# Weaving part of the gated merge into the attention, and a third convolution chunk into the loading of x

## The diff under test

Three chunks instead of two run while x comes in, and each of their twelve weight chunks has a slot of its own; the seventh x tile is loaded only after eight weight chunks are there. The eighth chunk's convolution ends by step 11 of the attention; from there 1.6 merge events a step follow: for each of the eight chunks the four products of tile 1 and one joint event for the samples (M4). These share two banks. The merge of tiles 2 to 4 comes after the attention, in a second pass that fetches the w_g chunks again. The sigmoid becomes a tanh with the factor 0.5 put at the end. The copies of the old cache rows to the output move from the end of the attention into the Q events.

```diff
-PRE_J, Q_J = 2, 7
-ITEMS = [(0, 0), (0, 1), (1, 0), (1, 1)] + [(j, t) for t in range(2, 5) for j in range(PRE_J)]
+
+MITEMS = [(j, 1) for j in range(8)] + [(j, t) for j in range(8) for t in range(2, 5)]
+NM = len(MITEMS)
+CONV_END, M_RATE = 11, 1.6
+
+PRE_J, Q_J = 3, 7
+ITEMS = [(0, 0), (0, 1), (1, 0), (1, 1), (2, 0), (2, 1)] + [(j, t) for t in range(2, 5) for j in range(PRE_J)]
...
+NPRE = 4 * PRE_J
+
+
+def slot(ch):
+    return ch if ch < NPRE else (ch - NPRE) % RING
+
+
+def slot_use(ch):
+
+    return 1 if ch < NPRE else (ch - NPRE) // RING + (2 if slot(ch) < NPRE else 1)
+
+
+def slot_next(ch):
+
+    return ch + NPRE if ch < RING else None if ch < NPRE else ch + RING
...
+                plan += [("W", ch) for ch in range(4, 8)]
+            elif x == 5:
+                plan += [("W", ch) for ch in range(8, NPRE)]
...
+    def merge():
+        for m, (j, t) in enumerate(MITEMS):
+            for e in range(4):
+                yield "M", m, e
+            if m < 8:
+                yield "M4", j
...
+    conv_w = sum(1.0 if ITEMS[k][1] else 0.25 for k in range(K_Q, NB) for _ in range(4))
+    conv_rate = conv_w / (CONV_END + LEAD + 1)
+    room = 0.0
     for i in range(-LEAD, NS + 3):
+        room += conv_rate if i <= CONV_END else M_RATE
+        slot = []
+        while room > 0:
+            if i <= CONV_END:
+                ke = next(todo, None)
+                if ke is None:
+                    break
+                slot.append(("B",) + ke)
+                room -= 1.0 if ITEMS[ke[0]][1] else 0.25
+            else:
+                slot.append(next(todo_m))
+                room -= 1.0
...
+        for n, ev in enumerate(slot):
+            if n == (len(slot) + 1) // 2:
+                add("PV", i - 1)
+            if ev[0] == "B":
+                conv(*ev[1:])
+            else:
+                merged(ev)
...
+    for ev in todo_m:
+        if ev[0] == "M" and ev[2] == 0 and ("ALONE",) not in plan:
+            plan.append(("ALONE",))
+        merged(ev)
+        if ev == ("M", NM - 12, 0):
+            add("L", "wo")
+    plan += [("M", NM, 0), ("M", NM, 1)]
...
+        def merge_bank(*ev):
+
+            if ev in shared:
+                return bank((6, 5)[shared.index(ev) % 2])
+            return bank(2 * ev[2] + ev[1] % 2)
...
+                if i == 6:
+
+                    e.wait_ge(d_ring[7], 16)
...
+                if ev[0] == "Q" and NX <= ev[1] < NX + 2 * NSEQ:
+
+                    q = (ev[1] - NX) // 2
+                    new, old = ((nks_d, cache_k), (nvs_d, cache_v))[(ev[1] - NX) % 2]
+                    e.dma_start(out=new[q, 0:120, :], in_=old[q, 8:128, :]).then_inc(d_copy, 16)
...
+                elif ev[0] == "M4":
+                    j = ev[1]
+                    g = shared.index(ev)
+                    e.wait_ge(*consumed(*shared[g - 2]))
+                    for n, src in enumerate((xnT, xnT, qT, obT)):
+                        ty = (0, 2, 1, 3)[n]
+                        for k in range(8):
+                            ins = e.matmul(merge_bank(*ev)[:, n * 128:(n + 1) * 128],
+                                           lhsT=ring[slot(32 + 4 * j + ty)][:, k, :], rhs=src[:, k, 2048:2176],
+                                           start=(k == 0), stop=(k == 7))
+                    ins.then_inc(s_ms, 1)
...
+                elif ev[0] == "M" and ev[1] < NM:
+                    _, m, ty = ev
+                    j, t = MITEMS[m]
+                    c0 = TILES[t][0]
+                    ch = (32 if m < 8 else 64) + 4 * j + ty
+                    if t < 3:
+                        e.wait_ge(d_ring[slot(ch)], 16 * slot_use(ch))
+                    if ty == 1:
+                        e.wait_ge(s_gate, 2 + 8 * t)
+                    elif ty == 3:
+                        e.wait_ge(s_ob, ITEM[7, t] + 1)
+                    if ev in shared:
+                        g = shared.index(ev)
+                        if g >= 2:
+                            e.wait_ge(*consumed(*shared[g - 2]))
+                        else:
+                            e.wait_ge((s_g, s_y3)[g], NB)
...
+            def gate_a(m):
+
+                e.wait_ge(s_sa, m + 1)
+                e.wait_ge(s_pa, m + 1)
+                e.scalar_tensor_tensor(out=sga[m % 2][:], in0=sga[m % 2][:], scalar=1.0, in1=merge_bank("M", m, 1),
+                                       op0=ALU.add, op1=ALU.mult).then_inc(s_m1, 1)
...
+                elif ch < NPRE:
+                    e.wait_ge(s_xn, 4 if ch < 8 else 6)
+                src = wb_d[ch] if ch < 32 else wg_d[ch % 32]
```

More of the change, by code:

```diff
@@ L50 @@
 LEAD = 3
+LATE_W = (34, 35)
 RING = 8
+NPRE = 4 * PRE_J
[5 more added lines that the diff above has]
+    return ch + NPRE if ch < RING else None if ch < NPRE else ch + RING
 FA_SHARE = 11
@@ L83, in conv @@
         if k < NB and ITEMS[k][1] == 4:
-            due.append([2, ("W", 4 * ITEMS[k][0] + e + RING)])
+            new = slot_next(4 * ITEMS[k][0] + e)
+            if new is not None and new not in LATE_W:
+                due.append([2, ("W", new)])
     def steps():
@@ L95, in make_plan @@
     for t in range(2, 5):
-        k = ITEM[1, t - 1]
+        k = ITEM[PRE_J - 1, t - 1]
         for n, ke in enumerate(((k - 1, 2), (k - 1, 3), (k, 0), (k, 1))):
@@ L107, in make_plan @@
             if x == 3:
-                plan += [("W", ch) for ch in range(4, RING)]
+                plan += [("W", ch) for ch in range(4, 8)]
+            elif x == 5:
+                plan += [("W", ch) for ch in range(8, NPRE)]
             if x in (10, 14):
@@ L129, in make_plan, with merged @@
             t += 1
-    done, rest = 0.0, 4 * (NB - K_Q)
-    for i in range(-LEAD, NS + 3):
+    def merge():
[4 more added lines that the diff above has]
+                yield "M4", j
+    def merged(ev):
+        add(*ev)
+        if ev[0] == "M4":
+            for e in range(4):
+                due.append([1 + e, ("W", slot_next(32 + 4 * ev[1] + e))])
+        elif ev[1] >= 8 and MITEMS[ev[1]][1] == 4 and MITEMS[ev[1]][0] < 6:
+            due.append([2, ("W", slot_next(64 + 4 * MITEMS[ev[1]][0] + ev[2]))])
+    todo_m = merge()
+    conv_w = sum(1.0 if ITEMS[k][1] else 0.25 for k in range(K_Q, NB) for _ in range(4))
+    conv_rate = conv_w / (CONV_END + LEAD + 1)
+    room = 0.0
+    for i in range(-LEAD, NS + 3):
+        room += conv_rate if i <= CONV_END else M_RATE
[10 more added lines that the diff above has]
+                room -= 1.0
         add("S0", i)
@@ L135, in make_plan @@
         add("FB", i)
[L136 to L147, removed]
+        for n, ev in enumerate(slot):
[5 more added lines that the diff above has]
+                merged(ev)
+        if len(slot) < 2:
+            add("PV", i - 1)
+        if i == 5:
+            plan.extend([("W", ch) for ch in LATE_W])
+        if i == CONV_END:
+            for ke in todo:
+                conv(*ke)
+    for ev in todo_m:
[5 more added lines that the diff above has]
+    plan += [("M", NM, 0), ("M", NM, 1)]
     for d in due:
         plan.append(d[1])
-    plan += [("W", ch) for ch in range(32 + RING, 64)]
     return plan
@@ L200, in build_program @@
     plan = make_plan()
+    M_ALONE = next(ev[1] for ev in plan[plan.index(("ALONE",)):] if ev[0] == "M")
+    shared = [ev for ev in plan[:plan.index(("ALONE",))] if ev[0] in ("M", "M4")]
     with contextlib.ExitStack() as st:
@@ L244, in build_program @@
         ring = [sb("ring%d" % i, 129216 + 2048 * i, [128, 8, 128], BF16) for i in range(RING)]
-        xbuf = [sb("xbuf%d" % i, 80384 + 4096 * i, [128, D]) for i in range(4)]
-        xnb = [sb("xnb%d" % i, 96768 + 2048 * i, [128, D], BF16) for i in range(2)]
-        nwb = sb("nwb", 100864, [128, D])
+        ring += [sb("ring%d" % (RING + i), R2 + 29696 + 2048 * i, [128, 8, 128], BF16) for i in range(NPRE - RING)]
+        xbuf = [sb("xbuf%d" % i, 84736 + 4096 * i, [128, D]) for i in range(4)]
+        xnb = [sb("xnb%d" % i, 101120 + 2048 * i, [128, D], BF16) for i in range(2)]
+        nwb = sb("nwb", R2 + 37888, [128, D])
         cbuf = sb("cbuf", R1, [128, 520])
@@ L271, in build_program @@
         za = [sb("za%d" % i, R2 + (32896, 16384)[i], [128, 8, 256]) for i in range(2)]
-        za_s = sb("za_s", 102144 if K_Q < NB else 129216 + 6 * 2048, [128, 8, 128])
+        za_s = sb("za_s", 129216 + 2048 * slot(LATE_W[0]), [128, 8, 128])
         PT = [sb("PT%d" % i, R2 + 41088 + 4096 * i, [128, 2, 2, 512], BF16) for i in range(2)]
@@ L277, in build_program @@
         onb = [sb("onb%d" % i, R2 + 51328 + 1024 * i, [128, 4, 128], BF16) for i in range(2)]
[L279 to L286, removed]
+        mix_s = sb("mix_s", R1 + 8192, [128, 8, 128], BF16)
+        mix_0 = sb("mix_0", R1, [128, 8, 512], BF16)
+        mix_1 = sb("mix_1", R2, [128, 8, 1536], BF16)
+        sga = [sb("sga%d" % i, R2 + 26624 + 2048 * i, [128, 512]) for i in range(2)]
+        sgb = [sb("sgb%d" % i, (R2 + 30720, R1 + 10240)[i], [128, 512]) for i in range(2)]
```

(183 more changed lines are left out.)

3 lines of the change are left out of this document (removed).

## What the kernel has to compute

```python
xn = _rms_norm(h, norm_w)
p = jnp.einsum('ntd,de->nte', xn, w_in)          # d 1024, e 8704
q, k, v, z_a, b, c, hc, z_b, g_a, g_b = jnp.split(p, _split_points(), axis=-1)
q = _rope(_rms_norm(q, q_norm_w), pos); k = _rope(_rms_norm(k, k_norm_w), pos)
o_a = attend(q, k, v, sinks)                     # window 128, 16 heads, 4 kv heads
u_ext = jnp.concatenate([conv_prefix, c * hc], axis=1)
o_b = b * _causal_conv(u_ext, conv_w)            # width 3
br_a = jnp.einsum('nte,ed->ntd', o_a * jax.nn.silu(z_a), w_proj_a)
br_b = jnp.einsum('nte,ed->ntd', o_b * jax.nn.silu(z_b), w_proj_b)
mixed = jax.nn.sigmoid(g_a) * br_a + jax.nn.sigmoid(g_b) * br_b
return h + jnp.einsum('ntd,de->nte', mixed, w_out)
```

## Baseline

| | before |
| --- | --- |
| time, median of 3 | 831.46 us (831.08 to 831.52) |
| profiled execution, its own time | 832.25 us |
| its span, slowest core | 831.2 us |
| TensorE busy | 759.5 us (91%) |
| VectorE busy | 501.5 us (60%) |
| ScalarE busy | 316.8 us (38%) |
| GpSimd busy | 77.5 us (9%) |
| DMA, mean | 86 GB/s |

### One profiled run, no edit

The page is one execution under the profiler, slowest core; times in us unless marked ns, Lnnn a source line. Parts: engine busy times, 40 slices in busy tenths (PEclk is TensorE's granted clock), DMA queues, the critical chain, the costliest instruction groups (busy, mean ns, idle before and its releaser), DMA issues.

```text
span 831.2 us, 15033 instructions; the slowest of 8 cores (821.5 to 831.2 us)
## 1 busy us (share of the span) xinstructions
PE 759.5 (91%) x4804; PEld 387.1 (47%) x4804; DVE 501.5 (60%) x831; ACT 316.8 (38%) x638; POOL 77.5 (9%) x161
## 2 busy tenths in 40 slices
PE   1689999999899998989999996599999999999998
PEld 1444444444444444456555554345454554554443
DVE  1456577899989999847988888323332232333343
ACT  3566454454344443456656656111111111111000
POOL 2312244010101000100000000000110110000000
PEclk9999999999999999989999998699999999999999
DMA  8836641161718123951111241695330330200983
GB/s 198 206 113 169 109 80 31 31 121 26 77 28 125 30 36 70 140 91 28 28 31 28 43 66 35 116 184 144 52 43 9 51 52 10 43 1 1 355 286 143
DMA packets 67084, 71.25 MB, mean 86 GB/s; under 512 B 46656, under 2 KB 47296, under 8 KB 66304
## 3 DMA queue, kind: packets, MB, share of 16 engines
q0 software_dynamic: 13360, 26.93, 21.2%
q1 hardware_dynamic: 53648, 43.37, 19.8%
HBM read 77.00 MB, written 13.51 MB: 109 GB/s over the span
## 4 chain that ended last, share of the span: by engine, by line
PE 67%; DVE 16%; issue 7%; DMA 5%; ACT 3%; DVEq 1%; SPq 0%; POOL 0%; ACTq 0%; POOLq 0%
PE p_pair L579 29%; PE p_pair L463 18%; PE p_pair L592 7%; PE p_pair L480 7%; DVE s_PT L772 3%; DMA s_qT<-s_qb 3%; PE p_pair L523 3%; DVE s_tCS L965 2%; DMA s_xbuf<-xin 2%; DVE s_qb L985 1%; DVE s_qr L950 1%; PE p_pair L553 1%; DVE s_qT L864 1%; PE p_pair L504 1%; DVE s_ybuf L792 1%
## 5 line engine op out<-in xcount | busy, mean ns | idle before, releaser
L463 PE MATMUL p_pair<-s_xnT,s_ring 128*128 128x512 bf16 (+2 forms) x1280 | 259.2, 356 | 10.4 <-DVE s_gbuf L801 4.0
L463 PEld LDWEIGHTS p_pair<-s_xnT,s_ring 128*128 128x128 bf16 x1280 | 116.9, 100 | 133.6 <-issue 21.7
L579 PE MATMUL p_pair<-s_xnT,s_ring 128*128 128x512 bf16 (+1 forms) x640 | 131.8, 350 | 5.4 <-DVE s_qT L864 5.4
L480 PE MATMUL p_pair<-s_wqkv,s_xnT 128*128 128x512 bf16 x416 | 98.3, 380 | 0.0
L579 PEld LDWEIGHTS p_pair<-s_xnT,s_ring 128*128 128x128 bf16 x640 | 58.7, 99 | 65.8 <-issue 5.8
L722 ACT ACTIVATE s_PT<-p_pair 128x1024 bf16<-128x1024 f32 x66 | 67.5, 1023 | 39.7 <-PE p_pair L504 35.7
L1027 DVE TENSOR_TENSOR s_m<-s_sgb,p_pair 128x512 f32<-128x512 f32 (+1 forms) x40 | 24.3, 608 | 88.9 <-PE p_pair L579 88.2
L523 PE MATMUL p_pair<-s_xnT,s_wza 128*128 128x256 bf16 (+1 forms) x576 | 72.4, 272 | 0.9 <-DVE s_za L881 0.3
L1024 DVE TENSOR_TENSOR s_m<-s_sga,p_pair 128x512 f32<-128x512 f32 (+1 forms) x40 | 24.3, 607 | 73.6 <-PE p_pair L579 73.6
L579 PE MATMUL p_pair<-s_qT,s_ring 128*128 128x512 bf16 (+1 forms) x320 | 65.8, 349 | 0.0
L579 PE MATMUL p_pair<-s_obT,s_ring 128*128 128x512 bf16 (+1 forms) x320 | 65.8, 349 | 0.0
(11 more groups left out here) (100 smaller groups left out, 843.6 us busy)
## 6 DMA issues: line engine op xcount, KB each, us to landing
s_xbuf<-xin SPq DMA_DIRECT2D x18, 512.0 KB, 6.7
s_xo<-xin SPq DMA_DIRECT2D x17, 512.0 KB, 8.6
y<-s_xo SPq DMA_DIRECT2D x34, 256.0 KB, 3.7
s_ring<-w_b POOLq DMA_DIRECT2D x32, 256.0 KB, 5.4
s_ring<-w_g POOLq DMA_DIRECT2D x32, 256.0 KB, 4.7
s_wqkv<-w_qkv POOLq DMA_DIRECT2D x6, 512.0 KB, 7.2
s_wza<-w_za POOLq DMA_DIRECT2D x8, 256.0 KB, 6.0
s_wo<-w_o POOLq DMA_DIRECT2D x2, 1024.0 KB, 31.0
```

The costliest lines, as they stand in the source:

```text
L463: ins = e.matmul(o, lhsT=ring[ch % RING][:, kk, :], rhs=xnT[:, kk, c0:c0 + width], start=(kk == 0), stop=(kk == 7))
L480: ins = e.matmul(bank(Q_BANK[t % 4]), lhsT=xnT[:, k, ucol(u)], rhs=wqkv[w % 2][:, k, :], start=(k == 0), stop=(k == 7))
L579: ins = e.matmul(o, lhsT=ring[ch % RING][:, k, :], rhs=src[:, k, c0:c0 + w], start=(k == 0), stop=(k == 7))
```

## Measured

Change in run time: -0.43%.

The changed kernel takes 827.55 us (median of 6; the lowest 827.01) against 831.49 us for the kernel before in the same rounds: ratio 0.9957, 95% interval 0.9946 to 0.9969. It is faster, but by 3.9 us and not by 20. The profiled execution took 829.32 us with a span of 828.0 us.

What follows compares the result with a forecast made beforehand. TensorE was taken to bound the kernel nearly everywhere, leaving its idle time to save. The terms summed as 831.5 - 18.6 - 2.5 - 4 + 5 = 811 us, 8 times in 10 between 799 and 823.

Steps and rivals of the forecast that it cites:

- the term for the start: Between 20 and 70 us, TensorE idle 11.8 us: a third convolution chunk fills some of this, 4 us saved.
- The loss between the start and the attention: From 108 to 348 us, the chunk leaves, VectorE nearly binds and TensorE's 7.3 us of idle grow by 5 us.
- The weave: Merge of the samples and tile 1 moved into the attention: 18.6 us saved from holes, 2.5 us from the clock.
- 18.6 us from holes: Attention: moved merge work fills TensorE's 28.6 us of holes, leaving 10 us.
- 2.5 from the clock: End of the attention, 500 to 530 us: TensorE's granted clock should stay up, 2.5 us saved.
- the 28.6 us that the forecast started from: TensorE's holes in the attention, 348 to 530 us, to be filled by an estimated 76 us of merge work.
- The feared way to end slower: Second w_g fetches and cache copies delay transposes and chunks: holes stay, Q stretch loses 10 us, about 838 us.

## Afterwards

### Why the prediction was wrong

The prediction was 811 us with a range from 799 to 823; the kernel took 827.55, against 831.49 before. The direction was right, the size was not.

- **The main cause: the wait of the seventh x tile for the eighth weight chunk costs 12 us.** With it taken out of the changed kernel, and nothing else, the time was 815.34 us instead of 827.55; added alone to the kernel before, it took that from 831.68 to 844.14 us. In the trace the load of that tile is issued at 39.14 us, when the weights have landed, and ends at 43.93. ScalarE waits 14.4 us to square it, with the finished sixth tile's copy behind that square in its program, and TensorE waits 14.9 us for this copy.
- **The step that failed** was the term for the start, where the prediction had a third convolution chunk fill part of TensorE's idle time and save 4 us. The diff showed the wait, and the sum has no term for it: it was put at nothing, without a reason, and cost 12.2 us. The prediction did not ask which engine meets the late tile first and what that engine has standing behind it. TensorE's idle time between 20 us and the first q/k/v product rose from 13.8 to 28.6 us. The Trainium skill says in "PSUM — Partial Sum Buffer", section "Engine vs sequencer instructions", that the queues of ScalarE, VectorE and GpSimd are strict FIFO. The trace agrees: the copy ran at 45.53 us, right behind the square, though its input had been transposed by 32 us. With the copy moved ahead of the square and the wait kept, the time was 823.17 us: TensorE's hole shrank to 7.6 us, because VectorE likewise stood 15.1 us at the same tile's norm.
- **The 4 us for the third chunk did not come even without the wait.** With the wait taken out, three chunks took 815.34 us and two chunks 812.80 us. From 20 to 70 us, where 11.8 us of idle time were to be filled, TensorE was idle 11.0 us with three chunks and 11.2 with two. Up to the first q, k or v product three left 14.7 us against 13.1 with two, on single cores, and cores of one run differ by more. So the idle time there was not the kind that this chunk fills: of TensorE's waits in that stretch, 13.8 us with three chunks and 12.4 with two were for normalized x tiles.
- **The loss between the start and the attention was right.** Forecast were 5 us more of idle time, since VectorE would be nearly as busy as TensorE once a chunk left. Without the wait it was 14.8 us with three chunks and 9.2 with two, 5.6 more; 14.3 us of the 14.8 and 8.7 of the 9.2 were waits for VectorE.
- **The weave was nearly right in sum, in part by luck.** Forecast were 18.6 us from holes and 2.5 from the clock, 21.1 together. With the weave alone (two chunks, no wait; the second fetch of w_g, the moved cache copies and the tanh included) the kernel took 812.80 us, 18.9 less than before. By the spans, 831.2 and 811.5 us, the idle time fell by 15.7 us and the busy time of the same matmuls by 4.0. From the first score to the lone merge the holes went from 24.7 to 13.3 us, 11.4 less; the 28.6 us that the forecast started from, counted from 348 us on, also held a wait of 3.9 us for transposed q ahead of the first score, which is gone too. So the holes gave less than the 18.6 us forecast and the busy time more than the 2.5, and the two misses partly cancel. The waits for masked scores closed as forecast, from 9.1 to 0.5 us. About 13 us of holes stay, 10 had been forecast; among them are 5.7 us for the exponentials of scores and 4.6 us before the lone merge, in whose chain the last attention tile's transposition by DMA takes 3.7 us.
- **The feared way to end slower did not come about.** The second fetch of the w_g chunks took the reads from 77.0 to 93.8 MB, and the cache copies moved, but no wait of TensorE for a weight chunk appears, and with two chunks the stretch up to the first score had 9.2 us of idle time, less than the 11.2 before.

In sum: -18.9 us for the weave, +2.5 for the third chunk, +12.2 for the wait, together -4.2 against the 3.9 measured. These add up by construction, as each is the difference of two timed kernels; the figure that stands apart is that of the wait added alone to the kernel before, which cost 12.5 us.

### What to carry to other kernels

A wait that only orders transfers is not free: follow the delayed tile to the first instruction that reads it on every engine, and look at what stands behind that instruction in program order. Here finished work for TensorE stood behind it on two engines, and the wait took back 12 of 16 us. Before filling idle time with more work, read what ends it: here, holes that ended with the arrival of a normalized x tile were not closed by a chunk that needs the same tiles. And when a change has parts, time each alone: the whole of this one, 0.4% faster, hid a part worth 2.3%.

### What was not expected of the hardware

- The 8.4 MB more that the second fetch of the w_g chunks brought (79.64 MB against 71.25 in all) cost no wait that the trace shows: the chunks landed in 6.2 us instead of 4.7 from their issue (4.9 with the weave alone), and the ring hid it.
- Without the wait, the seventh x tile was there by 29.84 us although weights came in beside it; making room for the weights had nothing to win at that point of this kernel.
- In the last 30 us of the attention before, TensorE was busy 15.1 us at a granted clock of 0.72; with its holes cut from 24.7 to 14.3 us, the whole attention ran at 0.99 against 0.93, nearer to the higher of the two levels. With the weave alone it was 0.98, still 0.76 in the 14 us ahead of the lone merge, and the busy time of the same matmuls fell by 4.0 us; how much of that is the clock was not measured apart.
